# Another order of the four row buffers in a decoder trunk's adaLN sums

**Trace summary.** How to read it: one execution, slowest core, us unless ns; L and a number is a source line. 1 busy time by engine, 2 the same in 40 slices (tenths; PEclk the granted TensorE clock), 3 DMA queues, 4 the chain that set the end, 5 groups by cost and what they waited for, 6 DMA issues and landing times.

```text
span 1037.1 us, 12476 instructions
## 1 busy us (share of the span) xinstructions
PE 1010.6 (97%) x4768; PEld 832.1 (80%) x4768; DVE 781.3 (75%) x915; ACT 525.1 (51%) x843; POOL 85.9 (8%) x160
## 2 busy tenths in 40 slices
PE   4999999999999999999999999999999999999997
PEld 3778888878888888888878888888878878888885
DVE  6798777889876897768886687777879887545485
ACT  1545453566465653545565644544468764434432
POOL 0011111000000011111000011111010010000000
PEclk9999999999999999999999999999999999999999
DMA  9999889847775499999829499899846648556541
GB/s 355 375 380 377 299 302 309 303 160 231 256 244 162 159 382 334 298 307 303 326 88 312 141 357 308 294 305 311 305 143 228 207 146 307 182 183 198 176 153 41
DMA packets 147491, 265.62 MB, mean 256 GB/s; under 512 B 8424, under 2 KB 98920, under 8 KB 147432
## 3 DMA queue, kind: packets, MB, share of 16 engines
q1 hardware_dynamic: 124448, 182.87, 52.0%
q0 software_dynamic: 20928, 75.53, 20.8%
q10 hardware_dynamic: 2056, 6.42, 2.0%
HBM read 263.75 MB, written 1.05 MB: 255 GB/s over the span
## 4 chain that ended last, share of the span: by engine, by line
PE 79%; DVE 11%; ACT 4%; issue 3%; DMA 2%; SPq 1%; DVEq 0%; ACTq 0%
PE psum L1412 17%; PE psum L1414 17%; PE psum L1413 17%; PE psum L1508 8%; PE psum L1510 8%; PE psum L1509 8%; DVE w_lo L944 3%; PE psum L1541 2%; ACT w_hi L578 2%; DMA raw<-in_w_ffn_in 1%; ACT psum L692 1%; PE psum L1434 1%; PE psum L1447 1%; DVE acc L992 1%; DVE qT L1136 1%
## 5 line engine op out<-in xcount | busy, mean ns | idle before, releaser
L944 DVE TENSOR_TENSOR w_lo<-raw,w_hi 128x2048 fp32r<-128x2048 f32 x164 | 371.5, 2285 | 62.7 <-ACT w_hi L578 62.7
L1412 PE MATMUL psum<-w_hi,hT_hi 128*128 128x512 f32 x896 | 355.8, 397 | 1.3 <-DVE w_lo L944 1.0
L1414 PE MATMUL psum<-w_hi,hT_lo 128*128 128x512 f32 x896 | 349.9, 391 | 0.0
L1413 PE MATMUL psum<-w_lo,hT_hi 128*128 128x512 f32 x896 | 349.1, 390 | 0.0
L578 ACT ACTIVATE w_hi<-raw 128x2048 fp32r<-128x2048 f32 x164 | 309.6, 1915 | 8.3 <-DMA raw<-in_w_ffn_in 6.2
L584 ACT ACTIVATE tmp<-psum 128x256 f32<-128x256 f32 x88 | 33.6, 383 | 339.8 <-PE psum L1414 339.8
L1412 PEld LDWEIGHTS psum<-w_hi,hT_hi 128*128 128x128 f32 x896 | 168.3, 188 | 37.1 <-issue 2.5
L1414 PEld LDWEIGHTS psum<-w_hi,hT_lo 128*128 128x128 f32 x896 | 168.2, 188 | 35.8
L1413 PEld LDWEIGHTS psum<-w_lo,hT_hi 128*128 128x128 f32 x896 | 168.5, 188 | 32.9
L1508 PE MATMUL psum<-w_hi,a_hi 128*128 128x512 f32 x368 | 147.9, 402 | 0.0
L1510 PE MATMUL psum<-w_hi,a_lo 128*128 128x512 f32 x368 | 143.9, 391 | 0.0
(11 more groups left out here) (166 smaller groups left out, 773.7 us busy)
## 6 DMA issues: line engine op xcount, KB each, us to landing
raw<-in_w_ffn_in SPq DMA_DIRECT2D x176, 512.0 KB, 5.6
raw<-in_w_ffn_out SPq DMA_DIRECT2D x88, 512.0 KB, 6.2
ada<-in_w_ada POOLq DMA_DIRECT2D x72, 512.0 KB, 6.3
qT<-in_w_ada POOLq DMA_DIRECT2D x56, 512.0 KB, 5.0
raw<-in_w_qkv_a SPq DMA_DIRECT2D x24, 512.0 KB, 4.9
raw<-in_w_o SPq DMA_DIRECT2D x16, 512.0 KB, 4.8
raw<-in_w_kv_b SPq DMA_DIRECT2D x16, 512.0 KB, 5.3
raw<-in_w_ada SPq DMA_DIRECT2D x4, 1024.0 KB, 16.2
```

The costliest lines, as they stand in the source:

```text
L944: nc.vector.tensor_tensor(lo_of(n), slot_of(n), hi_of(n).bitcast(F32), ALU.subtract)\
L1412: nc.tensor.matmul(dst, s_hi, m_hi, start=start, stop=False)
L1413: nc.tensor.matmul(dst, s_hi, m_lo, start=False, stop=False)
L1414: return nc.tensor.matmul(dst, s_lo, m_hi, start=False, stop=stop)
```

**Timings so far.**

| | before |
|---|---|
| median of 3 runs | 1037.89 us (1037.64 to 1038.16) |
| profiled execution, its own time | 1038.89 us |
| profiled execution, span | 1037.1 us |
| PE busy | 1010.6 us (97%) |
| DVE busy | 781.3 us (75%) |
| ACT busy | 525.1 us (51%) |
| POOL busy | 85.9 us (8%) |
| chain that ended last, by engine | PE 79%, DVE 11%, ACT 4%, issue 3%, DMA 2% |
| DMA, mean over the span | 256 GB/s |

**Reference program.**

```python
cond = jax.nn.silu(c)
for l in range(DEPTH):
    if l == N_A_LAYERS:
        kv_mod = (cond @ w_kv_ada + b_kv_ada).reshape(b, 2, d)
        kv = modulate(x, kv_mod[:, 0], kv_mod[:, 1]) @ w_kv_b
    mod = (cond @ w_ada[l] + b_ada[l]).reshape(b, 9, d)
    h = modulate(x, mod[:, 0], mod[:, 1])
    x = post_norm_residual(x, swiglu(h, w_ffn_in[l, 0], w_ffn_out[l, 0]), mod[:, 2], 0.5, ...)
    h = modulate(x, mod[:, 3], mod[:, 4])
    y = ...  # MoBA attention in layer 0, stick-breaking attention on the shared k, v in layer 1
    x = post_norm_residual(x, y @ w_o[l], mod[:, 5], 1.0, ...)
    h = modulate(x, mod[:, 6], mod[:, 7])
    x = post_norm_residual(x, swiglu(h, w_ffn_in[l, 1], w_ffn_out[l, 1]), mod[:, 8], 0.5, ...)
```

**Change tried.** The four places are used in the order 2, 3, 0, 1 instead of 0, 1, 2, 3 (units 7 and 18 still use places 0 and 1 alone). So a unit's rows 0 and 1 go into `qT`, and rows 2 and 3 into `ada`. For unit 2 the two rows into `qT` wait for two steps of `acc` (the staged part in `qT` has been added) instead of seventeen. For the units of `FREED_BY` (8, 13 and 19) the wait for `x_scaled` moves from row 2 to row 0.

```diff
     for u in range(2, UNITS):
         for row in range(8):
-            p = row % (2 if u in (GATE_OF[1], GATE_OF[4]) else 4)
+            p = row % 2 if u in (GATE_OF[1], GATE_OF[4]) else (row + 2) % 4
             loads[p] += 1
             found[u, row] = (p, loads[p], last[p])
             last[p] = MORE_STEPS + 8 * u + row + 1
...
                     place, _, free = ROW_AT[u, row]
 
-                    pool.wait_ge(acc_steps, free if free else MORE_STEPS + 16)
-                    if row == 2 and u in FREED_BY:
+                    pool.wait_ge(acc_steps, free if free else 2 if place >= 2 else MORE_STEPS + 16)
+                    if row == 0 and u in FREED_BY:
                         pool.wait_ge(x_scaled_done, 2 * FREED_BY[u] + 2)
                     pool.dma_start(ada_rows[place], ada_view(w)[:, row, j * D:(j + 1) * D])\
                         .then_inc(ada_in[place], 16)
```

**Outcome.** Change in run time: +0.92%.

The changed kernel takes 1047.85 us (median of 4 runs, 1046.60 to 1048.53), beside 1038.03 us before (also four runs by now): 1.0092 times as long, 95% interval 1.0080 to 1.0103, so 9.8 us slower. The profiled execution took 1048.53 us, its span is 1046.7 us (1037.1 before).

What follows compares the result with a forecast made beforehand. TensorE, working 97% of the span, was taken as the bound, losing time only where it is made to wait. The sum was 1037.9 + 5.0 + 0.5 = 1043.4 us, range 1040.3 to 1046.3.

Steps and rivals of the forecast that it cites:

- Slower, and through unit 8's late rows: Start of second feed-forward: VectorE idles about 5.7 us for unit 8's row 0; slower by over 0.2%, chance 0.90.
- a slack of 0.7 us: Second feed-forward: VectorE's product ends at 362.12 us, TensorE transposes it at 362.84, so 0.7 us of delay is absorbed.
- The delay of TensorE taken as all the loss there: Second feed-forward: about 5.0 us of VectorE's idle time reaches TensorE, and the sum adds just that.
- The early megabyte as a net 0.5 us: Start: unit 2's early rows delay it up to 2 us, later spare TensorE at most 2 us; plus 0.5 us net.
- Nothing later gives it back: After the second feed-forward: none of the 5.0 us is recovered, because TensorE hardly waits elsewhere.
- Units 13 and 19 are added much later: Units 13 and 19: their rows also arrive late but are added much later; no term in the sum.

**Why the prediction was wrong in size.**

The main cause: **unit 8's first two rows used to lie in `ada` long before they were needed; now they are loaded into `qT` only when x_scaled has read it, and VectorE adds them directly behind x_scaled.** VectorE stands idle for 5.5 us there (5.04 and 0.43 us in the trace) and TensorE for 4.7 us. With unit 2's rows taken out of the start, so that only this loss remained, the kernel took 1044.00 us beside 1037.97. With the old order from unit 8 on it took 1040.52 us, and TensorE went through the place as before the change.

- *Slower, and through unit 8's late rows.* This step held. About 5.7 us of idle VectorE were forecast and 5.5 us measured; a slack of 0.7 us was forecast and about 5.0 us of delay on TensorE; its transposition came 4.8 us later, apart from the 3.3 us that it was late already (8.14 in all).
- *The delay of TensorE taken as all the loss there.* This is one of the two steps that failed. The sum counted the wait at its length and TensorE's later work at its old speed. While TensorE stood still, its granted clock fell from 1.00 to 0.50, and behind the wait its products started 0.42 to 0.43 us apart instead of 0.23. The stretch from that transposition to the next took 13.71 instead of 11.14 us: 2.57 us more, so 7.4 us in place of 5.0. The Trainium skill gives nearly these two distances for products of 512 columns ("TensorE: Matmul & The Clock Gate", section "Wait — 56ns, not 53.3ns?": 426.7 ns cold and 215.7 ns warm); the trace agrees with the first, at 0.42 to 0.43 us, and lies some 5% above the second, at 0.22 to 0.23 us.
- *The early megabyte as a net 0.5 us.* This step failed as well. The 0.5 us was a choice between a delay of up to 2 us and a return of up to 2 us, and the delay was priced without the clock. (That TensorE works 97% of the span does not bound the return at 2 us, as the rest of the span is 26.5 us; the waits that vanished bear it out, though.) The early rows delayed the staged parts, and TensorE got its sums 2.3 us later; the forecast of up to 2 us was near that. But TensorE waited 2.1 us for them, the granted clock fell to 0.50 here too, and the first product came 4.65 us late. About 1.5 us came back through waits for weights and for a product that vanished, as forecast. Net it was 3.3 us in the trace, and 2.5 us (1.0012 to 1.0030 times the kernel before) when the early load was timed alone.
- *That the clock is the missing term* was tested by products of zeros that fill TensorE's two waits and shorten neither. With both filled the kernel took 1044.77 us beside 1048.64 us for the changed kernel on the same chip, 3.9 us less (3.2 by the ratios to the kernel before). Filling one wait alone moved the time by too little to be told from the changed kernel with certainty (1047.09 and 1046.18 us), though the trace showed the full clock each time. The transfers are not what slowed the products: with the wait at the second feed-forward filled they moved 370 GB/s from 370 to 380 us (380 in the changed kernel), and the stretch took 11.25 us.
- *Nothing later gives it back.* Nearly so: 1.1 us of 10.7 came back between the second feed-forward and the last norm. In the stage ahead of the last norm 0.6 us of it is a wait at a gate that vanished and 0.2 us a wait for normalised data that became shorter (0.9 instead of 1.1 us); where the rest lies stays open.
- *Units 13 and 19 are added much later.* TensorE shows no new wait in their stages.

Put together: 5.0 us forecast against 7.4 at the second feed-forward, 0.5 against 3.3 at the start, less the 1.1 that came back, make 9.6 us instead of 5.5. That carried the time past the upper end of the range, 1046.3 us.

**What to carry to other kernels.**

Where several buffers are used in rotation, ask which of them is free *early* at each handover, and give that one to the first consumer; a buffer that something else still reads belongs to the rows that are used last. When a matrix engine that was always busy is made to stand still, price the wait twice: its length, and the stretch at half clock behind it, which in these profiles added 0.3 to 0.6 of the wait at the second feed-forward (1.4 to 2.6 us on 4.6 to 5.0) and about as much again at the start (4.65 us in place of 2.3). An early load is not free when the transfers already run at their limit. Here they moved some 410 GB/s before and after, so 1.05 MB take about 2.6 us; x landed 2.9 us later and the sums came 2.3 us later.

**What the runs showed of the hardware.**

- What a wait of TensorE costs beyond its length, in clock, varied: behind nearly equal waits of 4.6 to 5.0 us the stretch to the next transposition took 1.4, 1.6, 2.5 and 2.6 us more (one profile each). The times followed the mean granted clock: of ten runs with the early megabyte alone the three at 0.991 took 1040.88 to 1041.83 us, the two at 0.995 took 1038.67 and 1038.99 us.
- The clock fell behind a shorter wait too: at the start, with the early megabyte alone, TensorE stood idle for 1.79 us and then worked on one-column sums and transpositions; from 36 to 38 us the granted clock was 0.50, and the second eight transpositions of x took 1.90 instead of 1.07 us. With the wait cut to 0.36 us by products of zeros the clock stayed at 1.00.
- Two rows of 512 KB on GpSimd's queue, issued at 13.8 us, landed in 8.2 us, while x, issued on SyncE's queue between 13.5 and 16.8 us, took 19.7 us: the later queue did not wait behind the transfers that the other had lined up.
